# The weighted output rows of the context tile are summed by VectorE instead of TensorE

**Trace summary.** One profiled execution on the slowest core, in us unless ns is written; L12 is line 12 of the kernel. 1 busy time (PEld: TensorE's weight loads), 2 busy tenths in 40 slices (PEclk: granted clock), 3 DMA queues, 4 the chain that ended last, 5 costly groups with the idle time before them and its releaser, 6 DMA issues.

```text
span 4679.0 us, 43338 instructions
## 1 busy us (share of the span) xinstructions
PE 3572.4 (76%) x14500; PEld 1666.8 (36%) x14500; DVE 2815.8 (60%) x6122; ACT 1465.8 (31%) x4313; POOL 1403.6 (30%) x1475
## 2 busy tenths in 40 slices
PE   5988896777777777777779888777777777777776
PEld 2655462222232223232236455423322222322222
DVE  3645686746756657654455556776576576675544
ACT  3255322222222222222232553222222222223222
POOL 1022003433433333433310220134334334343332
PEclk8998898999999999999989888899999999999999
DMA  4242119999999999999922301399999999999996
GB/s 180 64 159 79 55 55 367 414 415 413 401 415 415 406 420 412 414 404 419 420 92 70 128 24 64 128 412 399 410 409 412 419 410 418 412 417 417 419 414 283
DMA packets 213535, 1460.26 MB, mean 312 GB/s; under 512 B 23936, under 2 KB 24192, under 8 KB 48448
## 3 DMA queue, kind: packets, MB, share of 16 engines
q0 software_dynamic: 185952, 1355.11, 70.6%
q1 hardware_dynamic: 27360, 102.39, 6.4%
HBM read 1453.21 MB, written 4.19 MB: 311 GB/s over the span
## 4 chain that ended last, share of the span: by engine, by line
DMA 40%; PE 34%; DVE 13%; ACT 8%; issue 4%; POOL 1%; SPq 0%; ACTq 0%; DVEq 0%; POOLq 0%
DMA work<-expert_dram,work 24%; PE psum L790 18%; DMA hT<-expert_dram,work 15%; PE psum L566 7%; DVE work L1469 4%; DVE hT L1469 2%; ACT work L1011 2%; PE psum L638 2%; ACT work L1001 1%; PE psum L666 1%; DVE work L1130 1%; PE psum L601 1%; PE psum L687 1%; ACT work L904 1%; DVE stat L1229 1%
## 5 line engine op out<-in xcount | busy, mean ns | idle before, releaser
L790 PE MATMUL psum<-work 128*128 128x512 f32 x3416 | 1617.8, 618 | 565.0 <-ACT work L1011 557.7
L1469 DVE SCALAR_TENSOR_TENSOR work<-work,psum 128x1024 f32<-128x1024 f32 x854 | 1042.0, 1221 | 852.8 <-DMA work<-expert_dram,work 852.3
L1524 POOL DMA_INDIRECT work<-expert_dram,work x854 | 837.8, 981 | 1471.1 <-PE psum L790 1323.5
L790 PEld LDWEIGHTS psum<-work 128*128 128x128 f32 x3416 | 631.1, 194 | 1540.6 <-ACT work L1011 887.5
L790 PE MATMUL psum<-hT,work 128*128 128x512 f32 x1704 | 804.0, 615 | 287.9 <-ACT work L1011 281.4
L1001 ACT ACTIVATE work<-work,xinv 128x2 f32<-128x2 f32 x640 | 189.1, 295 | 2348.8 <-DVE work L1469 1572.5
L1469 DVE SCALAR_TENSOR_TENSOR hT<-hT,psum 128x1024 f32<-128x1024 f32 x426 | 519.7, 1220 | 421.0 <-DMA hT<-expert_dram,work 420.6
L1524 POOL DMA_INDIRECT hT<-expert_dram,work x426 | 419.1, 984 | 795.4 <-PE psum L790 651.3
L790 PEld LDWEIGHTS psum<-hT,work 128*128 128x128 f32 x1704 | 312.6, 193 | 773.4 <-ACT work L1011 445.9
L566 PE MATMUL psum<-hT,split 128*128 128x128 f16 (+1 forms) x2880 | 426.4, 308 | 59.5 <-DVE hT L1161 59.5
L1011 ACT ACTIVATE work<-const,work 128x128 f32<-128x128 f32 x1280 | 434.1, 386 | 0.0
(11 more groups left out here) (177 smaller groups left out, 2722.4 us busy)
## 6 DMA issues: line engine op xcount, KB each, us to landing
ring<-w_mod_dram SPq DMA_DIRECT2D x96, 512.0 KB, 4.4
ring<-w_in_dram SPq DMA_DIRECT2D x40, 512.0 KB, 3.5
ring<-w_query_dram SPq DMA_DIRECT2D x32, 512.0 KB, 3.5
work<-expert_dram,work POOLq DMA_INDIRECT x854, 8.5
ring<-w_out_dram SPq DMA_DIRECT2D x16, 512.0 KB, 3.6
hT<-expert_dram,work POOLq DMA_INDIRECT x426
work<-rpb_dram POOLq DMA_DIRECT2D x2, 2688.0 KB, 14.8
xT<-xT_dram SPq DMA_DIRECT2D x1, 2560.0 KB, 11.6
```

What stands on the lines that cost most here:

```text
L790: last = pe.matmul(out[:, cols_], diag[:, n % NDIAG, :], rows[n % NBUF][:, D + 512 * half:D + 512 * half + 512], start=(s == 0), stop=(s = ...
L1469: dve.scalar_tensor_tensor(u, u, 1.0, pair[t % 2], ALU.mult, ALU.mult, accum_out=act_in[:, s:s + 1]).then_inc(dot_done, 1)
L1524: pool.indirect_dma_start(rows[n % NBUF], None, a[f"expert{l}"], bass.IndirectOffsetOnAxis(expert[:, t % 2, s:s + 1], 0)).then_inc(row_in[ ...
```

**Timings so far.**

| | us |
|---|---|
| time before, median of 3 runs | 4691.77 |
| lowest and highest of the 3 | 4684.61, 4698.53 |
| the profiled execution: its own time | 4680.79 |
| the profiled execution: span of the core | 4679.0 |
| busy in the span: PE (TensorE) | 3572.4 |
| busy: DVE (VectorE) | 2815.8 |
| busy: ACT (ScalarE) | 1465.8 |
| busy: POOL (GpSimd) | 1403.6 |

**Task.**

```python
def peer_ffn(h, wq, keys, u, v):
    # ... product keys choose, for each token, e: 8 x 16 experts, g: their softmax weights
    def one(args):
        xb, eb, gb = args                                   # a block of 128 tokens
        a = jax.nn.gelu(jnp.einsum('tkd,td->tk', u[eb], xb))
        return jnp.einsum('tk,tkd->td', (a * gb.astype(a.dtype)), v[eb])
    # x = x + gate2 * peer_ffn(h2, ...)
```

**Patch.** In the context tile alone (t = 4, in both layers) the diagonal matrices and the products of TensorE go. VectorE computes `ctxsum = v * coef + ctxsum` in SBUF for each slot, three slots behind the dot product (`ADD_LAG`), and each add waits for the one before it. A buffer of this tile is released by its add (`row_added`) and one of the other tiles by TensorE's product as before. ScalarE's copy of the sum from PSUM goes too: TensorE transposes `ctxsum` where it lies.

```diff
--- before.py
+++ after.py
@@ -53,6 +53,7 @@
 SLOTS = HEADS * TOPK
 NBUF = 6
 NDIAG = 4
+ADD_LAG = 3
 LEAD = 12
 STEP = 2
 EXP_SLOT = 106
@@ -348,6 +349,7 @@
         assert len(rows) == NBUF and o + 4 * D + 512 <= y_at
         ysum = at(o_end + 4 * D, D)
         diag = at(o_end + 5 * D, NDIAG, P)
+        ctxsum = hflat[:, 4 * D:5 * D]
 
         psum = ctx.enter_context(nc.psum_tensor("psum", [P, 8, 512], F32))
         flat = psum[:].rearrange("p b n -> p (b n)")
@@ -461,6 +463,7 @@
         coef_done = sem("coef_done")
         diag_done = sem("diag_done")
         row_used = sem("row_used")
+        row_added = sem("row_added")
         sum_out = sem("sum_out")
         sum_turned = sem("sum_turned")
         y_added = sem("y_added")
@@ -477,6 +480,13 @@
         def roots(l, i):
 
             return l * ROOTS + i + 1
+
+        def released(n):
+
+            g, s = divmod(n, SLOTS)
+            if g % TT == TT - 1:
+                return row_added, SLOTS * (g // TT) + s + 1
+            return row_used, SLOTS * (g - g // TT) + s + 1
 
         N_INPUTS = 4
         block = ctx.enter_context(nc.Block())
@@ -766,9 +776,13 @@
 
             def turn_sum(l, t):
 
-                pe.wait_ge(sum_out, TT * l + t + 1)
+                if t < TT - 1:
+                    pe.wait_ge(sum_out, (TT - 1) * l + t + 1)
+                else:
+                    pe.wait_ge(row_added, SLOTS * (l + 1))
+                src = ysum if t < TT - 1 else ctxsum
                 for c in range(KC):
-                    last = pe.transpose(pair[t % 2][:, c * P:(c + 1) * P], ysum[:, c * P:(c + 1) * P], con("ident"))
+                    last = pe.transpose(pair[t % 2][:, c * P:(c + 1) * P], src[:, c * P:(c + 1) * P], con("ident"))
                 last.then_inc(sum_turned, 1)
 
             def experts(l):
@@ -784,10 +798,12 @@
                             turn_sum(l, t - 1)
                         if s == SLOTS // 2 and t + 1 < TT:
                             turn_rows(l, t + 1)
-                        pe.wait_ge(diag_done, n + 1)
+                        if t == TT - 1:
+                            continue
+                        pe.wait_ge(diag_done, n - SLOTS * l + 1)
                         for half in range(2):
                             cols_ = slice(512 * half, 512 * half + 512)
-                            last = pe.matmul(out[:, cols_], diag[:, n % NDIAG, :],
+                            last = pe.matmul(out[:, cols_], diag[:, (n - SLOTS * l) % NDIAG, :],
                                              rows[n % NBUF][:, D + 512 * half:D + 512 * half + 512],
                                              start=(s == 0), stop=(s == SLOTS - 1))
                         last.then_inc(row_used, 1)
@@ -981,7 +997,7 @@
 
             def sum_copy(l, t):
 
-                act.wait_ge(row_used, SLOTS * (TT * l + t + 1))
+                act.wait_ge(row_used, SLOTS * ((TT - 1) * l + t + 1))
                 if t > 0:
                     act.wait_ge(sum_turned, TT * l + t)
                 act.activation(ysum, pair[2 + t % 2], ACT.Copy).then_inc(sum_out, 1)
@@ -1004,13 +1020,13 @@
                         for k in range(2):
                             act.activation(coef[:, s + k:s + k + 1], act_out[:, s + k:s + k + 1], ACT.Copy,
                                            scale=weight[:, t % 2, s + k:s + k + 1]).then_inc(coef_done, 1)
-                        for k in range(2):
+                        for k in range(2 if t < TT - 1 else 0):
+                            d = n + k - SLOTS * l
                             act.wait_ge(coef_done, n + k + 1)
-                            if n + k >= NDIAG:
-                                act.wait_ge(row_used, n + k - NDIAG + 1)
-                            act.activation(diag[:, (n + k) % NDIAG, :], con("ident"), ACT.Copy,
+                            if d >= NDIAG:
+                                act.wait_ge(row_used, d - NDIAG + 1)
+                            act.activation(diag[:, d % NDIAG, :], con("ident"), ACT.Copy,
                                            scale=coef[:, s + k:s + k + 1]).then_inc(diag_done, 1)
-                sum_copy(l, TT - 1)
 
             for c in range(FIRST_CHUNK):
                 mod_copy(0, c)
@@ -1468,7 +1484,21 @@
                         u = rows[i % NBUF][:, 0:D]
                         dve.scalar_tensor_tensor(u, u, 1.0, pair[t % 2], ALU.mult, ALU.mult,
                                                  accum_out=act_in[:, s:s + 1]).then_inc(dot_done, 1)
+                        if t == TT - 1 and s >= ADD_LAG:
+                            row_add(s - ADD_LAG)
                     done[0] = min(done[0] + n, SLOTS)
+
+                def row_add(s):
+
+                    i = SLOTS * (TT * l + TT - 1) + s
+                    v = rows[i % NBUF][:, D:2 * D]
+                    dve.wait_ge(coef_done, i + 1)
+                    if s == 0:
+                        last = dve.tensor_scalar(ctxsum, v, coef[:, 0:1], None, ALU.mult)
+                    else:
+                        dve.wait_ge(row_added, SLOTS * l + s)
+                        last = dve.scalar_tensor_tensor(ctxsum, v, coef[:, s:s + 1], ctxsum, ALU.mult, ALU.add)
+                    last.then_inc(row_added, 1)
 
                 def residual(t):
 
@@ -1494,6 +1524,8 @@
                             dots(t, s - done[0])
                             tick_at_start(seg, k)
                     dots(t, SLOTS)
+                for s in range(SLOTS - ADD_LAG, SLOTS):
+                    row_add(s)
                 residual(TT - 1)
 
             modulation(0, 0, FIRST_MOD, 1)
@@ -1520,7 +1552,7 @@
                     for s in range(SLOTS):
                         n = SLOTS * (TT * l + t) + s
                         if n >= NBUF:
-                            pool.wait_ge(row_used, n - NBUF + 1)
+                            pool.wait_ge(*released(n - NBUF))
                         pool.indirect_dma_start(
                             rows[n % NBUF], None, a[f"expert{l}"],
                             bass.IndirectOffsetOnAxis(expert[:, t % 2, s:s + 1], 0)).then_inc(row_in[n % NBUF], 16)
```

**Estimate beforehand.** The prediction took the longer hold of the six gather buffers to set the context tile's pace, 2.8 us a slot. Terms of +80, +6 and +8 us made 4691.77 + 94, about 4785 us; range 4722 to 4860 us.

**Effect.** The kernel now needs 1.8% more time.

| | before | after |
|---|---|---|
| time, median of 5 runs each, us | 4684.61 | 4765.22 |
| lowest and highest, us | 4672.45, 4698.53 | 4762.78, 4790.73 |
| the profiled execution, us | 4680.79 | 4790.73 |

The ratio of after to before is 1.018, 95% interval 1.0147 to 1.0213: slower by 81 us in the medians. The profiled execution of after is the slowest of its five, 26 us above their median. So its rows show where the time goes, and its span overstates how much.

What follows compares the result with a forecast made beforehand.

Steps and rivals of the forecast that it cites:

- the gather buffers are released too late: Context tile: row n is released after dot n+3 and add n, slots take 2.8 us, +80 us over 256 slots.
- The removed work gives nothing back: Context tile: the products that go are off the limiting path, as all DMA engines are busy; no gain.
- VectorE alone at 2.55 us a slot, slower than the DMA: Context tile: dot, accumulator read and add need about 2.55 us a slot, 0.06 us above the DMA's 2.49.
- The loop's length: Context tile: three slots take at least 2.65 + 5.5 = 8.2 us; 2.8 us a slot was taken.
- The prediction's way to no loss: Context tile: gathers landing within 4.8 us would let VectorE's 2.5 us a slot fit; 4689 us, not slower; chance 0.05.
- The next layer's weights inside layer 0's context tile, +6 us: Layer 0's context tile: VectorE's work on the next layer's weights is no longer hidden, about +6 us.
- TensorE's low clock behind its idle stretch, +8 us: Norm behind each context tile: after some 350 us idle, TensorE's sums likely start at the lower clock, about +8 us.
- The end nets to nothing: Kernel's end: ScalarE's copy of the sum goes, but the last adds follow the last dot; nothing net.

**Why the prediction was right, and where a term was off.**

The prediction said 4785 us, slower, for one main reason; the time is 4765 us, and the reason holds. Two smaller terms do not: what VectorE's own work would take, and what TensorE's low clock would cost. A slot below is one gather with its dot product and its add; the context tile has 128 in each layer.

**Main cause: the gather buffers are released too late.** With the add three slots behind its dot, a buffer's next gather starts only when the dot three slots on and the add behind it are done. In the trace of the changed kernel most gathers in the chain take 5.4 to 5.9 us from issue to the dot that waits for them, dot and add about 2.7 us up to the next issue, 8.39 us in one turn of this loop, and three slots share the turn: 2.80 us a slot where the DMA alone gave 2.49. Over a whole context tile the turn, from one accumulator read to the third after it, has a median of 8.57 us in layer 0 and 8.37 us in layer 1. Changing only the lag shows that this is the cause. With the adds two slots behind their dots and all else alike the kernel took 4689.07 us, 1.0008 times the kernel before (0.9993 to 1.0024); with four slots it took 5080.94 us. With four slots and adds of 32 of the 1024 columns, so that VectorE did less than in the kernel before, it still took 4934.49 us.

**The removed work gives nothing back: right, though only the trace of before speaks for it.** The claim was that TensorE's products and ScalarE's diagonals were off the limiting path, since all DMA engines were busy. With the adds two slots behind they are gone, and the kernel is within its uncertainty of the one before. But VectorE needs 2.49 us a slot there, as much as the DMA, so that run could have shown no gain. The ground for the claim stays the DMA share of 1.01 and the 420 GB/s inside the context tile before.

**VectorE alone at 2.55 us a slot, slower than the DMA: this term failed.** The price of the add was right (1.28 us, taken from a multiply-add of the same size elsewhere in the kernel). The sum was not: its rows, 1.22, 0.08 and 1.28 us, add up to 2.58, of which it took 2.55, and the records overlap. It also was no part of the sum that gave 4785 us. With the adds two slots behind, where VectorE never pauses, dot to add is 1.15 us and add to dot 1.34 us, in all 2.49 us, which is the DMA's pace to the hundredth. So VectorE's work costs little by itself, 6 us in the medians with an uncertainty of -3 to +11 us; its place in the loop costs the rest. The Trainium skill, in "VectorE: DVE Perf Modes", section "The TRN2 errata", puts an fp32 tensor_tensor add of N elements at (N + 151) / 0.96 ns; for 1024 that would be an estimate of 1224 ns. The adds here are scalar_tensor_tensor operations and measure 1281 ns, and the measurement decides.

**The loop's length: right in kind and nearly in size.** The prediction had 2.65 us from a row's landing to the next issue, where the trace has 2.7, and 5.5 us for the gather at least. It took 2.8 us a slot, and priced that at 80 us. It did so from one row of the kernel before: an early gather, which no long queue held up, took 5.5 us to its dot. The median time to landing, 8.5 us, would have misled, as most of the excess is queueing that goes away when fewer gathers are under way. The Trainium skill, in "DMA: Bandwidth & Descriptors", section "Anatomy of one DMA", gives about 2.0 us plus bytes / 436e3, an estimate of 4.4 us for this 1.05 MB. The trace shows 5.4 us as the shortest, of which 0.94 us is GpSimd's issuing instruction. The prediction's way to no loss needed a landing within 4.8 us; none came in under 5.3 us in any trace.

The median turn gives 2.86 and 2.79 us a slot in the two layers, the mean 2.98 and 2.89, as 19 of the 78 gathers in the chain took 6.7 to 8.4 us. With the adds four slots behind, two gathers at most under way and the DMA 70 to 75% busy, 2 of 122 took more than 6.5 us. So these late landings came with three gathers under way and the DMA 95 to 98% busy, likely when gathers ran close behind each other; no run takes that apart. In the profiled execution the two context tiles lost 102 us where the prediction had 86. That execution was 26 us slower than the median one, and how the tiles fared in the median one no trace shows.

**The next layer's weights inside layer 0's context tile, +6 us: the sign fits, the size stays open.** VectorE has 10.4 us of other work in layer 0's context tile and 2.1 us in layer 1's. The layer 0 tile lost 54.6 us and the layer 1 tile 47.3 us, a difference of 7.3 us. With the adds two slots behind the same difference is 4.5 us, with four slots 1.1 us. Each is one profiled execution, and no run took this work away.

**TensorE's low clock behind its idle stretch, +8 us: this term failed.** The clock does fall: the granted clock is 0.50, the lower level of 1.2 GHz, all through the context tile, during which TensorE is idle. That agrees with the Trainium skill, "TensorE: Matmul & The Clock Gate", Part 1, which has an idle TensorE at 1.2 GHz and a busy one at 2.4 GHz: with TensorE at work in the same tile before, the granted clock was 1.00. What the term had wrong is the kernel before, in which the norm's sums start at a low clock too. There TensorE idles 3.0 us between the transposes and the final norm, and the granted clock falls as well. The first 6 us of the norm and the 6 us behind them, before and then after the change:

```profile
4647.00:4653.00 6.00, 5.75 (x11) 2.96 (x12) 0.00 (x0) 2.30 (x4) 0.00 (x0) 0.55 0.00 0
4653.00:4659.00 6.00, 5.74 (x23) 3.15 (x21) 0.23 (x1) 4.23 (x5) 0.00 (x0) 1.00 0.00 0
...
4757.00:4763.00 6.00, 5.84 (x12) 3.02 (x13) 0.00 (x0) 2.20 (x4) 0.00 (x0) 0.55 0.00 0
4763.00:4769.00 6.00, 5.69 (x23) 3.10 (x21) 0.28 (x1) 4.23 (x5) 0.00 (x0) 1.00 0.00 0
```

The granted clock (third from the right) is 0.55 and then 1.00 in both, so the 32 matmuls of the final norm take 11.55 us in place of 11.50. Those of the norm between the layers take 10.56 us in place of 11.45, with a granted clock of 0.66 and 0.57 in their first 6 us. Only the eight transposes ahead of each norm are slower, 1.98 us in place of 1.11. From the last dot of layer 0 to the first of layer 1 the kernel took 667.4 us in place of 665.7, and from the last dot to the end 42.0 in place of 41.7. The term was about 0 to 2 us, not 8. Of the 20 us between 4785 and 4765 us, 6 to 8 are this and 7 are the prediction's starting point, a median of 4691.77 us that is 4684.61 us with two more runs.

**The end nets to nothing: right.** ScalarE's copy of the sum goes, but the last adds follow the last dot. From the last accumulator read to the first transpose it is 6.1 us before (4637.06 to 4643.14) and 5.5 us after (4746.66 to 4752.16).

**What to carry to other kernels.**

When work moves to another engine, write down when it releases each buffer, not only how long it takes. With B buffers and a release that comes k slots behind the arrival, B - k slots share one turn of gather latency plus the work up to the release; the pace is the largest of that quotient, the engine's own time a slot and the DMA's, and here one slot of lag (8.39 us over 3 in place of 4) was the loss, but for a few us. That quotient is a floor: near the DMA's own pace the mean slot came out longer here, 2.9 to 3.0 us where the turn shown gave 2.80. Take the gather's latency from a place in the trace where the queue is short, since the median in a full queue is mostly queueing; and when an engine's sum is priced from rows, look at start-to-start times, as ends and accumulator reads overlap.

**What the runs showed of the hardware.**

- VectorE's dot of 128x1024 f32 with a PSUM operand and its add of the same size with all operands in SBUF follow each other at 1.15 us (dot to add) and 1.34 to 1.35 us (add to dot), though the records say 1.22, 0.08 and 1.28 us.
- The gathers of 1 MB in the chain took a median of 5.5 to 5.6 us from issue to landing with up to two under way, 5.6 to 5.8 us with three (a quarter of them 6.7 to 8.4 us), 7.2 to 7.4 us with four and 8.5 us in the kernel before. The queue brought 252 GB/s with two, 353 to 367 with three and 413 to 420 with four.
- Beside adds in SBUF that keep VectorE 95 to 97% busy, gathers into the same memory still ran at 413 to 420 GB/s (418 to 420 before). GpSimd's issuing instruction took no longer: 37.50 us for 40 of them in a window of 100 us, and 37.56 us before.
- After about 3 us without a matmul, between the transposes and the final norm of the kernel before, TensorE's granted clock was 0.55 in the first 6 us of the norm; after some 360 us without one it was 0.55 too. In both it was 1.00 in the 6 us behind.
